# One gather of 8 KB rows from a joined table, and weights made slot by slot, in a transformer block with retrieved experts

## The chip, the cores and the metric

The kernel runs on one core of one Trainium2 chip. The metric is the device time of one execution in microseconds. The kernel before took 1817.38 us as the median of three runs (1799.12 to 1818.28).

## The reference

One block works on 512 tokens of width 1024, all in float32. The first part normalizes x with a shift and a scale made from c, projects it, runs a pooling mixer on half of the channels and an attention with 8 heads and top-k key selection on the other half, and adds the output projection to x. The last part is what the change touches, a retrieval of single-neuron experts:

```python
# per block of 128 tokens: xb (128, 1024)
q = (xb @ wq).reshape(128, 8, 2, 128)
s = einsum('thpd,hpnd->thpn', q, sub_keys)        # two halves of 128 keys per head
s1, i1 = top_k(s[:, :, 0], 16); s2, i2 = top_k(s[:, :, 1], 16)
cand = s1[..., :, None] + s2[..., None, :]        # 256 candidates per head
top_s, pos = top_k(cand, 16)                      # 16 experts per head, 128 per token
eid = take(i1 * 128 + i2, pos)                    # of 16384 experts
g = softmax(top_s)
a = gelu(einsum('td,thkd->thk', xb, u_tab[eid]))  # dot with the expert's U row
out = einsum('thk,thkd->td', g * a, v_tab[eid])   # weighted sum of the V rows
```

Every token needs 128 rows of U and 128 rows of V, each of 1024 float32 (4 KB). For 512 tokens these are 131072 rows, 537 MB.

## The kernel before

The tokens lie in four tiles of 128, one token to a partition. The program is written out by hand for each engine: it has no planner, and semaphores order the engines. It first makes the modulation, the projections, keys and values of all tokens (up to some 250 us). Then the work of a tile is cut into 71 **front pieces** (`front_piece(j, i)`, one function on PE, one on ACT and one on DVE, each with its share of piece i): pieces 0 to 9 score the keys, 10 to 26 select them (`MAX8` and `MATCH_REPLACE8` on DVE), 27 to 38 are the heads (logits and transposes on PE, bias and minimum on DVE, exponential and copy on ACT), 39 to 49 the output projection and the second normalization, 50 to 70 the expert queries and the selection of experts (`top_of_blocks`, `top_sums` and `pick` on DVE). Tile 0's first 59 pieces (`SPLIT`) run alone.

After that comes the **ring**, one loop over 512 slots (4 tiles times 128 experts per token). In slot s POOL gathers one U row per token into one of four U buffers (L509), with the slot's column of `eid` as row indices. DVE multiplies it with the token's row and sums (L1244, result in `dots`). After 16 slots ACT does gelu on the 16 dots (L917) and DVE multiplies with the gates (L1252). Sixteen slots behind the U row, POOL gathers the V row of the same expert into one of four V buffers (L513), ACT makes a diagonal matrix of the 128 weights from the identity (L923, four buffers), and PE adds diagonal times V rows to the accumulator in two halves (L752). Each half is 2 of the 4 `MATMUL` rows of a slot in the trace, as float32 takes two passes. After a tile's 128th slot DVE multiplies the accumulator with the gate row and adds it to x (L1261, L1262), SP stores it, and PE may start the next tile's sum (`fin_ready`).

The front pieces of the next tile stand between the slots, at the same s on every engine (L355 to L365: `behind[s]`; a piece's place follows from `WEIGHT`). POOL runs only the gathers in this part, in order: U of slot s, then V of slot s - 16. It waits for `experts_ready` once in 32 slots, for `u_used` or `v_used` of the slot four back in that ring, and once for `qi_done`, since the V buffers hold the projections' input `hT` until then. SP loads the next tile's inputs and the query weights meanwhile.

## Time and profile before

| | |
|---|---|
| median of three runs (lowest to highest) | 1817.38 us (1799.12 to 1818.28) |
| span of the profiled execution | 1806.2 us, 16138 instructions |
| PE busy | 1432.6 us (79%), granted clock 0.959 |
| DVE busy | 1156.9 us (64%) |
| ACT busy | 342.7 us (19%) |
| POOL busy | 1176.6 us (65%) |
| bytes moved | 602.47 MB, mean 334 GB/s |
| gathers | 1024, 79.3% of the 16 DMA engines' span |

The profile gives for the profiled execution its span alone, from the first to the last instruction; the median of the runs is 11.2 us more. Busy times are unions of the instructions of one engine. Matmuls overlap, so PE's busy time is not PE at its peak. "DMA share" is the mean busy share of the 16 DMA engines in a stretch; it can come out a little over 1. The idle time named beside an instruction is what its engine waited ahead of it, with what released it; "issue" is idle time in which the profile shows no such cause.

### The profile page before, as it was taken

Reading aid. Unit: us, or ns where it says so; the run is one execution under the profiler, and the core shown is the slowest. Engines: PE = TensorE matmul, PEld = TensorE weight load, DVE = VectorE, ACT = ScalarE, POOL = GpSimd, SP = SyncE. Lnnn points to the kernel's source line nnn. Section 1 sums busy time; section 2 is a strip of 40 time slices with the busy share of each in tenths; the row PEclk is TensorE's granted clock in tenths of the full one; section 3 lists DMA queues with packets and bytes.
Section 4 is the critical chain, followed back from the end, with each engine's and each line's share of the span. In section 5 each row is a group of like instructions: output and inputs, shape, how many; then the busy total and the mean of one; then the engine's idle time right before and its main releaser. Section 6 shows DMA issues by size and latency. Waiting matters only on the chain.

```text
span 1806.2 us, 16138 instructions
## 1 busy us (share of the span) xinstructions
PE 1432.6 (79%) x4357; PEld 682.0 (38%) x4357; DVE 1156.9 (64%) x2900; ACT 342.7 (19%) x817; POOL 1176.6 (65%) x1042
## 2 busy tenths in 40 slices
PE   2985887586789897878988986879989876777777
PEld 2452345342234454223434542224445532222223
DVE  6578835677765589776554887775557885444441
ACT  3111111111232211123211211214121111111111
POOL 0045302777777777777777776777777777777773
PEclk8997888799999999999999998999999989999999
DMA  9753444999999999999999999999999999999996
GB/s 340 269 209 106 155 160 155 323 383 363 332 382 359 361 332 363 353 364 410 369 361 377 365 345 343 346 364 368 364 381 382 342 337 365 384 379 396 406 409 242
DMA packets 179712, 602.47 MB, mean 334 GB/s; under 512 B 18456, under 2 KB 20584, under 8 KB 179624
## 3 DMA queue, kind: packets, MB, share of 16 engines
q0 software_dynamic: 147456, 536.94, 79.3%
q1 hardware_dynamic: 29416, 61.63, 9.4%
q10 hardware_dynamic: 2752, 2.88, 0.4%
q8 instruction: 36, 0.59, 0.1%
q14 instruction: 52, 0.43, 0.1%
HBM read 596.27 MB, written 4.98 MB: 333 GB/s over the span
## 4 chain that ended last, share of the span: by engine, by line
issue 32%; POOL 30%; DMA 17%; PE 11%; DVE 9%; POOLq 0%; SPq 0%; ACT 0%; DVEq 0%; ACTq 0%
POOL ring L498 30%; DMA ring<-in_peer_v,eid 10%; DMA ring<-in_peer_u,eid 6%; PE A L574 5%; PE acc L752 3%; DVE wq_sb L989 2%; PE A L681 1%; DVE ring L1244 1%; DVE small L955 1%; DMA wq_sb<-in_ada_w 1%; PE B L719 1%; DVE small L952 0%; DVE small L954 0%; DVE small L1046 0%; PE T L541 0%
## 5 line engine op out<-in xcount | busy, mean ns | idle before, releaser
L752 PE MATMUL acc<-ring,diag 128*128 128x512 f32 x2048 | 992.6, 617 | 279.0 <-DMA ring<-in_peer_v,eid 164.5
L1244 DVE SCALAR_TENSOR_TENSOR ring<-ring,front 128x1024 f32<-128x1024 f32 x512 | 621.5, 1224 | 468.2 <-DMA ring<-in_peer_u,eid 467.2
L498 POOL DMA_INDIRECT ring<-in_peer_v,eid x512 | 582.7, 1138 | 201.4 <-issue 98.8
L498 POOL DMA_INDIRECT ring<-in_peer_u,eid x512 | 530.4, 1036 | 271.3 <-issue 148.4
L752 PEld LDWEIGHTS acc<-ring,diag 128*128 128x128 f32 x2048 | 364.1, 193 | 829.0 <-issue 541.2
L923 ACT ACTIVATE diag<-cst,wts 128x128 f32<-128x128 f32 x512 | 188.3, 396 | 587.4 <-PE acc L752 513.6
L719 PEld LDWEIGHTS B<-front,wq_sb 128*128 128x128 f32 x1024 | 125.3, 196 | 36.5 <-issue 21.1
L719 PE MATMUL B<-front,wq_sb 128*128 128x128 f32 x1024 | 126.5, 279 | 15.2 <-DMA wq_sb<-in_peer_wq 15.2
L478 POOL TENSOR_TENSOR wq_sb<-wq_sb,modc 128x4096 f32<-128x4096 f32 x2 | 14.0, 7010 | 90.1 <-DMA wq_sb<-in_ada_w 90.1
L574 PE MATMUL A<-ring 128*128 128x512 f32 x128 | 59.3, 621 | 1.2 <-DVE ring L1009 1.2
L574 PE MATMUL A<-front,ring 128*128 128x512 f32 x128 | 57.6, 604 | 0.0
L989 DVE SCALAR_TENSOR_TENSOR wq_sb<-wq_sb,modc 128x256 f32<-128x256 f32 x84 | 50.9, 682 | 0.0
L917 ACT ACTIVATE gel<-dots 128x16 f32<-128x16 f32 x32 | 6.9, 216 | 200.8 <-DVE ring L1244 200.7
L1244 DVE DVE_READ_ACCUMULATOR ring<-ring,front 128x1 f32 x512 | 42.1, 82 | 0.0
L574 PEld LDWEIGHTS A<-ring 128*128 128x128 f32 x128 | 25.2, 201 | 31.1 <-issue 30.0
L886 ACT ACTIVATE gates<-gates 128x32 f32<-128x32 f32 x16 | 3.7, 229 | 174.2 <-DVE gates L1203 174.2
L574 PEld LDWEIGHTS A<-front,ring 128*128 128x128 f32 x128 | 24.3, 195 | 27.6 <-issue 27.6
L854 ACT ACTIVATE pr<-lg,small 128x128 f32<-128x128 f32 (+3 forms) x32 | 18.0, 562 | 73.9 <-DVE small L1124 72.3
L681 PE MATMUL A<-wout_sb,tile_in 128*128 128x512 f32 x64 | 31.1, 634 | 0.0
L681 PE MATMUL A<-wout_sb,attT 128*128 128x512 f32 x64 | 28.7, 594 | 0.7 <-ACT attT L871 0.7
L490 POOL TENSOR_TENSOR wout_sb<-wout_sb,wk 128x4096 f32<-128x4096 f32 x1 | 8.9, 8937 | 30.6 <-ACT wout_sb L827 30.6
L532 PE MATMUL acc<-ones,wq_sb 128*128 128x1 f32 x64 | 11.4, 299 | 20.6 <-DVE wq_sb L989 20.6
(178 smaller groups left out, 1056.5 us busy)
## 6 DMA issues: line engine op xcount, KB each, us to landing
wq_sb<-in_ada_w SPq DMA_DIRECT2D x8, 2048.0 KB, 10.9
wq_sb<-in_peer_wq SPq DMA_DIRECT2D x4, 2048.0 KB, 14.8
ring<-in_peer_u,eid POOLq DMA_INDIRECT x512, 6.3
ring<-in_peer_v,eid POOLq DMA_INDIRECT x512, 6.3
ring<-in_ada_w SPq DMA_DIRECT2D x2, 2048.0 KB, 12.9
front<-in_ada_w SPq DMA_DIRECT2D x2, 2048.0 KB, 14.2
ring<-in_w_in SPq DMA_DIRECT2D x2, 2048.0 KB, 8.3
front<-in_w_in SPq DMA_DIRECT2D x2, 2048.0 KB, 10.3
```

Of the source, the lines that this page charges most:

```text
L478: nc.gpsimd.tensor_tensor(w, w, scol.unsqueeze(2).broadcast_to([P, KT, 512]), ALU.mult).then_inc(pool_step, 1)
L498: pool.indirect_dma_start(buf[s % NB], None, table, bass.IndirectOffsetOnAxis(ap=eid[:, j % 2, r:r + 1], axis=0),).then_inc(landed[s % NB] ...
L532: last = mm(modcol[:, 4 * a + b:4 * a + b + 1], partial[:, a % 2, b * P:(b + 1) * P], ones[:, 0:1], start=True, stop=True)
L574: last = mm(o, mine, every, start=(k == 0), stop=(k == KT - 1))
L681: last = mm(A[half][:, :], src, wout_sb[:, k, half * 512:(half + 1) * 512], start=(k == 0), stop=(k == KT - 1))
L719: last = mm(B[1][:, b * P:(b + 1) * P], wq_sb[:, g, k, b * P:(b + 1) * P], h2T[:, k * P:(k + 1) * P], start=(k == 0), stop=(k == KT - 1))
L752: last = mm(acc[half][:, :], diag[:, m % NB, :], vbuf[m % NB][:, half * 512:(half + 1) * 512], start=(r == 0), stop=(r == SLOTS - 1))
L854: fn(pr[:, h % 2, 0:W], lg[:, h % 2, 0:W], ACT.Exp, bias=mn8[:, h:h + 1], scale=-1.0, accum_out=rs8[:, h:h + 1]).then_inc(expd, 1)
L923: fn(diag[:, m % NB, :], ident, ACT.Copy, scale=wts[:, q % 2, k:k + 1]).then_inc(diag_ready, 1)
L955: step(after().scalar_tensor_tensor(out=t, in0=t, scalar=-0.5, in1=var, op0=ALU.mult, op1=ALU.mult))
L989: ins = v.scalar_tensor_tensor(out=o, in0=w[:, k, cut], scalar=scol[:, k:k + 1], in1=o, op0=ALU.mult, op1=ALU.add)
L1244: v.scalar_tensor_tensor(out=buf, in0=buf, scalar=1.0, in1=front[:, 1 + j % 2, :], op0=ALU.mult, op1=ALU.mult, accum_out=dots[:, n % 2, k: ...
```

## The change

The host joins U and V into one table whose row holds an expert's U row and then its V row (8 KB). One gather per slot fetches both into one of five buffers of 8 KB per partition (`place` lays them over the ten rows of `ring`, so that the first three don't touch `hT`). The lag of 16 slots between U and V is gone: in slot s DVE makes the dot, ACT gelu of that one column, the product with the gate and the diagonal (two buffers instead of four), and PE its matmuls. `dots`, `gel` and `wts` have four columns in place of two blocks of 16. The pieces' places move by five slots, the close of a tile stands in DVE's order two slots after the tile's last slot instead of 16, and to make room `attT` moves into `prT`, one half of `gate1` into `score`, and the descriptors' scratch memory is halved.

```diff
@@ -37,7 +37,8 @@
 PH = 8
 PK = 16
 SLOTS = PH * PK
-NB = 4
+NB = 5
+DB = 4
 
 
 
@@ -80,7 +81,7 @@
 
 
 def hymba_block(nc, x, c, ada_w, ada_b, norm1_g, w_in, pool_w, pool_scale, pool_out_g, q_norm_g,
-                k_norm_g, attn_out_g, w_out, norm2_g, peer_wq, peer_subkeys, peer_u, peer_v, const,
+                k_norm_g, attn_out_g, w_out, norm2_g, peer_wq, peer_subkeys, peer_uv, const,
                 out):
     spill = nc.dram_tensor("spill", (NT, 3, P, SEQ), F32).ap()
 
@@ -105,7 +106,6 @@
         skT = sb("skT", [P, 16, P])
         tile_in = sb("tile_in", [P, 3, SEQ])
         front = sb("front", [P, 4, D])
-        attT = sb("attT", [P, 512])
         gate2 = sb("gate2", [P, D])
         odd_x = sb("odd_x", [P, D])
         cst = sb("cst", [P, NCST])
@@ -127,10 +127,10 @@
         csel = sb("csel", [P, 2, 32])
         eid = sb("eid", [P, 2, SLOTS], U32)
         gates = sb("gates", [P, 2, SLOTS])
-        dots = sb("dots", [P, 2, PK])
-        gel = sb("gel", [P, 2, PK])
-        wts = sb("wts", [P, 2, PK])
-        diag = sb("diag", [P, NB, P])
+        dots = sb("dots", [P, DB])
+        gel = sb("gel", [P, DB])
+        wts = sb("wts", [P, DB])
+        diag = sb("diag", [P, 2, P])
 
         A = [bank("A0"), bank("A1")]
         T = [bank("T0"), bank("T1")]
@@ -140,9 +140,12 @@
         ident = cst[:, C_ID:C_ID + P]
         xts = [front[:, 0, :], odd_x[:, :]]
         h2T = front[:, 3, :]
-        hT = ring[:, NB:2 * NB, :].rearrange("p a n -> p (a n)").rearrange("p (k t) -> p k t", k=KT)
-        ubuf = [ring[:, b, :] for b in range(NB)]
-        vbuf = [ring[:, NB + b, :] for b in range(NB)]
+        attT = prT[:, 1, :]
+        hT = ring[:, 4:8, :].rearrange("p a n -> p (a n)").rearrange("p (k t) -> p k t", k=KT)
+        place = [8, 0, 2, 4, 6]
+        uvbuf = [ring[:, b:b + 2, :].rearrange("p a n -> p (a n)") for b in place]
+        ubuf = [ring[:, b, :] for b in place]
+        vbuf = [ring[:, b + 1, :] for b in place]
 
 
         room = wq_sb[:, :, :, :].rearrange("p g k n -> p (g k n)")
@@ -165,7 +168,7 @@
         normed = prT
         pooled_sb = lg[:, 0, :]
         pool_n = lg[:, 1, :]
-        gate1 = [wk[:, :], attT[:, :]]
+        gate1 = [wk[:, :], score[:, :]]
 
         ones = sb("ones", [P, P])
 
@@ -193,8 +196,7 @@
         kidx_twice = sem("kidx_twice")
         qi_saved = [sem(f"qi_saved{b}") for b in range(2)]
         spilled = [sem(f"spilled{b}") for b in range(3)]
-        u_landed = [sem(f"u_landed{b}") for b in range(NB)]
-        v_landed = [sem(f"v_landed{b}") for b in range(NB)]
+        uv_landed = [sem(f"uv_landed{b}") for b in range(NB)]
 
         rowsT_ready = sem("rowsT_ready")
         cols_ready = sem("cols_ready")
@@ -359,9 +361,9 @@
         for j in range(1, NT):
             for n in range(PIECES):
                 if j == 1 and n < SPLIT:
-                    s_at = 58 + (SLOTS - 3 - 58) * sum(WEIGHT[:n]) // sum(WEIGHT[:SPLIT])
+                    s_at = 58 + (SLOTS - 8 - 58) * sum(WEIGHT[:n]) // sum(WEIGHT[:SPLIT])
                 else:
-                    s_at = SLOTS * j - 3 + SLOTS * (sum(WEIGHT[:n]) - sum(WEIGHT[:SPLIT])) // sum(WEIGHT)
+                    s_at = SLOTS * j - 8 + SLOTS * (sum(WEIGHT[:n]) - sum(WEIGHT[:SPLIT])) // sum(WEIGHT)
                 behind.setdefault(s_at, []).append((j, n))
 
         block = ctx.enter_context(nc.Block())
@@ -490,27 +492,20 @@
                 nc.gpsimd.tensor_tensor(w, w, gate1[half].unsqueeze(1).broadcast_to([P, KT, 512]),
                                         ALU.mult).then_inc(wout_gated, 1)
 
-            def gather(table, buf, landed, used, s):
-                if s >= NB:
-                    pool.wait_ge(used, s - NB + 1)
-                    pool.wait_ge(landed[s % NB], 16 * (s // NB))
-                j, r = divmod(s, SLOTS)
-                pool.indirect_dma_start(
-                    buf[s % NB], None, table,
-                    bass.IndirectOffsetOnAxis(ap=eid[:, j % 2, r:r + 1], axis=0),
-                ).then_inc(landed[s % NB], 16)
-
             pool.wait_ge(projected, ITEMS)
             pool.wait_ge(partial_ready[1], 6)
-            for s in range(NT * SLOTS + PK):
-                if s < NT * SLOTS:
-                    if s % (2 * PK) == 0:
-                        pool.wait_ge(experts_ready, s // (2 * PK) + 1)
-                    gather(peer_u[0], ubuf, u_landed, u_used, s)
-                if s == PK:
+            for t in range(NT * SLOTS):
+                j, r = divmod(t, SLOTS)
+                if t % (2 * PK) == 0:
+                    pool.wait_ge(experts_ready, t // (2 * PK) + 1)
+                if t == 3:
                     pool.wait_ge(qi_done, 4)
-                if s >= PK:
-                    gather(peer_v[0], vbuf, v_landed, v_used, s - PK)
+                if t >= NB:
+                    pool.wait_ge(v_used, t - NB + 1)
+                pool.indirect_dma_start(
+                    uvbuf[t % NB], None, peer_uv[0],
+                    bass.IndirectOffsetOnAxis(ap=eid[:, j % 2, r:r + 1], axis=0),
+                ).then_inc(uv_landed[t % NB], 16)
 
 
         @block.tensor
@@ -738,8 +733,8 @@
                 front_piece(0, i)
                 for b in QI_BEHIND.get(i, ()):
                     qi_block(b)
-            for s in range(NT * SLOTS + PK):
-                m = s - PK
+            for s in range(NT * SLOTS):
+                m = s
                 if m >= 0:
                     j, r = divmod(m, SLOTS)
                     if r == 0 and j == 0:
@@ -747,9 +742,9 @@
                     if r == 0 and j >= 1:
                         pe.wait_ge(fin_ready, j)
                     pe.wait_ge(diag_ready, m + 1)
-                    pe.wait_ge(v_landed[m % NB], 16 * (m // NB + 1))
+                    pe.wait_ge(uv_landed[m % NB], 16 * (m // NB + 1))
                     for half in range(2):
-                        last = mm(acc[half][:, :], diag[:, m % NB, :], vbuf[m % NB][:, half * 512:(half + 1) * 512],
+                        last = mm(acc[half][:, :], diag[:, m % 2, :], vbuf[m % NB][:, half * 512:(half + 1) * 512],
                                   start=(r == 0), stop=(r == SLOTS - 1))
                     last.then_inc(v_used, 1)
                 for piece in behind.get(s, ()):
@@ -907,20 +902,17 @@
                 front_piece(0, i)
                 for b in QI_BEHIND.get(i, ()):
                     qi_block(b)
-            for s in range(NT * SLOTS + PK):
-                m = s - PK
-                n, k = divmod(s, PK)
-                if k == 0 and n >= 1:
-                    act.wait_ge(u_used, PK * n)
-                    if n >= 3:
-                        act.wait_ge(wts_ready, n - 2)
-                    fn(gel[:, (n - 1) % 2, :], dots[:, (n - 1) % 2, :], ACT.Gelu).then_inc(gelu_done, 1)
-                if m >= 0:
-                    q = m // PK
-                    act.wait_ge(wts_ready, q + 1)
-                    if m >= NB:
-                        act.wait_ge(v_used, m - NB + 1)
-                    fn(diag[:, m % NB, :], ident, ACT.Copy, scale=wts[:, q % 2, k:k + 1]).then_inc(diag_ready, 1)
+            for s in range(NT * SLOTS):
+                j, r = divmod(s, SLOTS)
+                at = s % DB
+                act.wait_ge(u_used, s + 1)
+                fn(gel[:, at:at + 1], dots[:, at:at + 1], ACT.Gelu).then_inc(gelu_done, 1)
+                act.wait_ge(gelu_done, s + 1)
+                fn(wts[:, at:at + 1], gel[:, at:at + 1], ACT.Copy, scale=gates[:, j % 2, r:r + 1]).then_inc(wts_ready, 1)
+                act.wait_ge(wts_ready, s + 1)
+                if s >= 2:
+                    act.wait_ge(v_used, s - 1)
+                fn(diag[:, s % 2, :], ident, ACT.Copy, scale=wts[:, at:at + 1]).then_inc(diag_ready, 1)
                 for piece in behind.get(s, ()):
                     front_piece(*piece)
 
@@ -1126,6 +1118,8 @@
                             scalar=3e38, op0=ALU.add, op1=ALU.min, accum_out=mn8[:, h:h + 1]), biased, n + 1)
                 elif i == END:
                     dve.wait_ge(pv_done, 8 * j + 8)
+                    if j == 0:
+                        dve.wait_ge(wout_gated, 2)
                     o3 = score[:, :].rearrange("p (h n) -> p h n", h=8)
                     sq = lg[:, 0, :]
                     step(after().reciprocal(rr8, rs8))
@@ -1233,25 +1227,16 @@
 
             for i in range(SPLIT):
                 front_piece(0, i)
-            for s in range(NT * SLOTS + PK + 1):
-                n, k = divmod(s, PK)
+            for s in range(NT * SLOTS + 1):
                 if s < NT * SLOTS:
                     j = s // SLOTS
-                    dve.wait_ge(u_landed[s % NB], 16 * (s // NB + 1))
-                    if k == 0 and n >= 2:
-                        dve.wait_ge(gelu_done, n - 1)
+                    dve.wait_ge(uv_landed[s % NB], 16 * (s // NB + 1))
+                    if s >= DB:
+                        dve.wait_ge(gelu_done, s - DB + 1)
                     buf = ubuf[s % NB]
                     v.scalar_tensor_tensor(out=buf, in0=buf, scalar=1.0, in1=front[:, 1 + j % 2, :], op0=ALU.mult,
-                                           op1=ALU.mult, accum_out=dots[:, n % 2, k:k + 1]).then_inc(u_used, 1)
-                if k == 0 and 1 <= n <= NT * PH:
-                    m = n - 1
-                    dve.wait_ge(gelu_done, m + 1)
-                    if m >= 2:
-                        dve.wait_ge(diag_ready, PK * (m - 1))
-                    h = m % PH
-                    v.tensor_tensor(wts[:, m % 2, :], gel[:, m % 2, :], gates[:, (m // PH) % 2, h * PK:(h + 1) * PK],
-                                    ALU.mult).then_inc(wts_ready, 1)
-                r = s - PK
+                                           op1=ALU.mult, accum_out=dots[:, s % DB:s % DB + 1]).then_inc(u_used, 1)
+                r = s - 2 if s < NT * SLOTS else s
                 if r >= SLOTS and r % SLOTS == 0:
                     j = r // SLOTS - 1
                     dve.wait_ge(v_used, SLOTS * (j + 1))
@@ -1269,7 +1254,7 @@
 
 
 _INS = ["x", "c", "ada_w", "ada_b", "norm1_g", "w_in", "pool_w", "pool_scale", "pool_out_g", "q_norm_g",
-        "k_norm_g", "attn_out_g", "w_out", "norm2_g", "peer_wq", "peer_subkeys", "peer_u", "peer_v"]
+        "k_norm_g", "attn_out_g", "w_out", "norm2_g", "peer_wq", "peer_subkeys", "peer_uv"]
 
 
 def kernel(**inputs):
@@ -1278,8 +1263,9 @@
     from concourse import mybir as _mybir
     from concourse.bass_utils import run_bass_kernel_spmd as _run
 
-    nc = _bacc.Bacc("TRN2", target_bir_lowering=False, num_devices=1, dynamic_dma_scratch_size=8192)
+    nc = _bacc.Bacc("TRN2", target_bir_lowering=False, num_devices=1, dynamic_dma_scratch_size=4096)
     arrays, args = {}, []
+    inputs["peer_uv"] = _np.concatenate([_np.asarray(inputs["peer_u"]), _np.asarray(inputs["peer_v"])], axis=-1)
     for name in _INS + ["const"]:
         a = constants() if name == "const" else _np.ascontiguousarray(inputs[name])
         arrays[f"in_{name}"] = a
```

## Rows read from the trace of the kernel before

**Rows 1.** The page: tenths busy in 40 slices; queues with packets, MB, share.

```profile
POOL 0045302777777777777777776777777777777773
...
DMA  9753444999999999999999999999999999999996
...
q0 software_dynamic: 147456, 536.94, 79.3%
q1 hardware_dynamic: 29416, 61.63, 9.4%
```

**Rows 2.** Busy time by stretch; the first row names the columns.

```profile
core 0: us, PE busy (x) PEld busy (x) DVE busy (x) ACT busy (x) POOL busy (x), PEclk, DMA share, GB/s
1154.70:1211.50 56.80, 38.78 (x81) 13.54 (x80) 45.50 (x90) 9.20 (x22) 44.90 (x40) 1.00 0.98 363
1211.50:1266.10 54.60, 52.63 (x180) 24.98 (x180) 28.59 (x56) 19.25 (x46) 41.14 (x39) 1.00 0.97 366
1266.10:1336.40 70.30, 60.82 (x150) 26.02 (x149) 40.65 (x91) 11.58 (x30) 52.21 (x50) 0.98 0.98 364
1336.40:1402.30 65.90, 62.70 (x267) 37.08 (x267) 43.39 (x116) 12.72 (x32) 50.06 (x49) 1.00 1.00 388
1402.30:1497.80 95.50, 76.33 (x254) 38.56 (x252) 80.75 (x266) 17.91 (x42) 70.75 (x62) 0.95 0.95 341
1497.80:1767.00 269.20, 194.86 (x399) 67.75 (x400) 124.99 (x209) 39.95 (x105) 206.14 (x199) 1.00 1.01 391
1767.00:1806.20 39.20, 31.75 (x70) 12.22 (x68) 4.09 (x7) 6.42 (x17) 13.14 (x14) 0.98 0.64 219
```

**Rows 3.** The timeline, 1699 to 1703 us: start, us, engine, instruction, idle before.

```profile
1699.65 0.94 POOL L498 DMA_INDIRECT ring<-in_peer_v,eid  x1 [0.31 <-issue]
1699.87 1.23 DVE L1244 SCALAR_TENSOR_TENSOR ring<-ring,front 128x1024 f32<-128x1024 f32 x1 [1.33 <-DMA ring<-in_peer_u,eid]
1700.76 0.40 ACT L923 ACTIVATE diag<-cst,wts 128x128 f32<-128x128 f32 x1 [2.16 <-PE acc L752]
1700.89 1.01 POOL L498 DMA_INDIRECT ring<-in_peer_u,eid  x1 [0.30 <-issue]
...
1701.25 1.95 PE L752 MATMUL acc<-ring,diag 128*128 128x512 f32 x4 [0.60 <-ACT diag L923]
...
1702.21 0.94 POOL L498 DMA_INDIRECT ring<-in_peer_v,eid  x1 [0.30 <-issue]
```

**Rows 4.** The page, costliest groups: the gathers (busy, mean ns, idle before).

```profile
L498 POOL DMA_INDIRECT ring<-in_peer_v,eid x512 | 582.7, 1138 | 201.4 <-issue 98.8
L498 POOL DMA_INDIRECT ring<-in_peer_u,eid x512 | 530.4, 1036 | 271.3 <-issue 148.4
```

**Rows 5.** Busy time by stretch in the ring's first part, columns as in rows 2.

```profile
301.00:336.60 35.60, 10.26 (x61) 9.27 (x59) 24.31 (x65) 1.77 (x2) 18.72 (x16) 0.67 0.93 342
336.60:459.60 123.00, 93.23 (x264) 42.05 (x264) 88.24 (x252) 23.80 (x56) 91.95 (x86) 0.96 0.97 362
...
475.00:518.80 43.80, 29.05 (x61) 10.12 (x60) 32.67 (x82) 8.02 (x19) 34.35 (x32) 1.00 0.96 358
518.80:554.80 36.00, 34.36 (x114) 15.97 (x113) 19.38 (x43) 14.26 (x41) 27.89 (x27) 1.00 1.00 383
```

**Rows 6.** The timeline of POOL: its first gather.

```profile
295.72 1.11 POOL L498 DMA_INDIRECT ring<-in_peer_u,eid  x1 [87.39 <-DVE eid L1230]
```

**Rows 7.** Groups of ACT by shape, 1211.5 to 1266.1 us: busy, mean ns, idle before.

```profile
L854 ACT ACTIVATE pr<-lg,small 128x512 f32<-128x512 f32 x8 | 5.8, 722 | 26.7 <-DVE small L1124 26.6
L864 ACT ACTIVATE prT<-T 128x512 f32<-128x512 f32 x8 | 4.7, 586 | 5.8 <-PE B L662 5.8
L854 ACT ACTIVATION_READ_ACCUMULATOR pr<-lg,small 128x1 f32 x8 | 1.5, 186 | 0.0
L917 ACT ACT_TABLE_LOAD x1 | 1.3, 1283 | 0.0
...
L917 ACT ACTIVATE gel<-dots 128x16 f32<-128x16 f32 x1 | 0.2, 216 | 0.0
```

**Rows 8.** Busy time in one stretch, the dots' line alone.

```profile
1402.30:1497.80 95.50, 36.05 (x62) 0.95 0.95 341
```

**Rows 9.** The chain of waits, 1767 to 1806 us: start, us, what.

```profile
1791.40 4.98 DMA ring<-in_peer_v,eid
...
1796.52 3.83 PE acc L752 x8
...
1800.37 0.71 DVE acc L1261
```

## The prediction, made before the changed kernel was run

> **What bounds the kernel now.** I read the page's slices first: from about 300 us on the transfers are at 9 tenths in every slice but the last, and POOL mostly at 7 [rows 1]. So the stretch of the experts (slot 0's dot at 301 us, slot 511's at 1767 us) is 81% of the span, and the question is who sets its pace of 2.86 us per slot. The queue table comes next [rows 1]: nearly all bytes are gathers, one gather is 128 packets of 4 KB. Then I cut the last third of the trace at the dots of slots 293, 313, 332, 356, 380, 410 and 511, that is at the ends of the next tile's kinds of front pieces: top-k, heads, output projection, queries (first half), queries and experts (second half), then no pieces at all, then the tail [rows 2]. The stretches hold 20, 19, 24, 24, 30 and 101 slots. The reader is to see three different limits: beside heads and queries PE is busy 52.6 of 54.6 and 62.7 of 65.9 us; beside the experts' selection DVE is busy 80.8 of 95.5; and where there are no pieces, 2.67 us per slot with no engine above POOL's 77%, but the DMA share 1.01. The timeline of that last stretch [rows 3] settles it: a pair of gathers every 2.56 us, and POOL in it 0.94 + 1.01 us busy and twice 0.3 us of issue, with no wait for a buffer. So POOL (2.55) and the transfers (1.05 MB in 2.56 us, 409 GB/s) are bound together. Over the whole run the gathers average 1.14 and 1.04 us instead of 0.94 [rows 4]: many start while a dot is on DVE and end only after it.
>
> **The change, part by part.** All is against this execution's span of 1806.2 us; the median of the runs shown is 1817.4, so 11.2 us lie around the span, and I add them at the end.
>
> POOL: of 1024 gathers 512 remain, 1.24 us each (gather and issue) if the cost is per row index: POOL is no limit any more. The trace has no gather of 8 KB rows. Bounds: one costs 0.94 us (as now) or two together 1.88 (if it goes by bytes); even 1.88 + 0.3 is under 2.5. I take 0.94, since 128 row indices are what both have.
>
> Transfers: bytes stay. A packet of the 2 KB queue moved 61.63 MB in 9.4% of 16 engines, 22.7 GB/s an engine; the 4 KB gathers 23.4 [rows 1]. Doubling once brought 3%; doubling again brings at least 0 and at most another 3%: a slot's floor is 2.49 to 2.56 us, I take 2.5.
>
> The cycle of one of five buffers: POOL to landed, 5.0 us for 0.5 MB [rows 9], 1.3 less queueing but 1.25 more bytes, say 5.1; dot 1.23 + 0.08; gelu 0.22 [rows 7], the gate's multiplication, now on ACT and as small, 0.2; diagonal 0.40; four matmuls 1.96 [rows 3]; five hand-overs of some 0.06 to 0.1, read between ACT's end and PE's start in [rows 3]: 9.6, and up to 0.5 if a gather starts behind a dot. Five buffers at 2.5 give 12.5, so 2.5 to 3 us of slack. Before, dots and matmuls ran 16 slots apart on four buffers each; now a late piece on DVE, ACT or PE holds the same buffers. A DVE piece of selection is (80.8 - 36.1) / 9 = 5.0 us [rows 2, 8]; it makes the next dot 5.0 + 1.3 - 2.5 = 3.8 us late, about what slack plus the queued gather hide. Alone it costs 0 to 1.3; I take 0.5.
>
> Added waits: ACT waits for its own gelu and product (0.06 us each, the hand-over above; its diagonal and the pieces stand behind); ACT may be two diagonals ahead of PE, not four; DVE may be four dots ahead of gelu, not a block of 16, which binds only in ACT's long slots. The product leaves DVE, one small operation per 16 slots: 0.
>
> Now the stretches, us saved (-) or lost (+):
> - Head. The first 16 slots took 35.6 us [rows 5] because only U was fetched. They moved 342 GB/s x 35.6 us = 12.2 MB, of which some 17 gathers are 8.9; 3.3 MB are weights, x and queries that SP sends in the same time. Now it is 17 slots at 2.5 us, 8 us for SP's loads and 3 of first latency: 53 from the first gather at 295.7 us [rows 6], against 41. **+12**.
> - Slots 16 to 57: 123.0 us for 42 slots [rows 5] become 42 x 2.5 = 105, plus 7 for eight selections and three places where ACT follows PE. **-11**.
> - Top-k pieces: 2.84 and 2.92 us per slot [rows 2, 5]. DVE needs 1.3 for the dot and 1.4 for a piece ((45.5 - 20 x 1.3) / 14), PE only 1.96. At 2.6 these two give -5 and -5; for the tile between I take -2, so as not to count its better luck twice. **-12**.
> - Heads. Here ACT takes the place. It now does gelu in every slot, so each softmax piece needs the table of Exp and then Gelu's again: 2 x 1.28 + 0.72 + 0.19 + the copy 0.59 = 4.06 us [rows 7] on top of 0.9 for gelu, gate and diagonal. Eight such pieces in 12 slots: 8 x 4.06 + 12 x 0.9 = 43.3 us, against 12 x 54.6 / 19 = 34.5 now [rows 2]; less 3 of slack, +6. With 384 columns I take the same, +7; for the first of the three, packed into 13 slots that now take 36.0 us [rows 5], +10. **+23**.
> - Output projection: PE is busy 60.8 of 70.3 us, in four lumps of (60.8 - 24 x 1.96) / 4 = 3.4 us beside the slots; both kernels queue behind them. 0.
> - Queries and experts: after each of four query copies ACT must reload Gelu (1.28) and do gelu and gate before the next diagonal; PE waits 1.5 us longer, **+6** over three tiles. In the second half DVE's 80.8 us for 30 slots is 2.7; today 3.18 with POOL in the way; at 3.1 less the tile's close, **-9**. The close (4 operations of 0.70 us) [rows 9] now stands before PE's first matmul of the next tile as it did; its 5 us of idle PE stay.
> - First pieces of a tile: **-2**.
> - Slots 410 to 510: 269.2 / 101 = 2.67 [rows 2] become 2.53. **-14**.
> - Tail: 39.2 us [rows 2], PE working off 16 slots [rows 9]. Now one slot (1.3 + 1.1 + 1.9), the close 2.9 and the store 3 remain, 11. **-28**.
>
> Sum: 12 - 11 - 12 + 23 + 6 - 9 - 2 - 14 - 28 = -35, a span of 1771, 1782 with what lies around it; 2% under the median. The table in DRAM and the moved buffers (attT, gate1) cost nothing: POOL has gated both halves of W_out 87 us before its first gather [rows 6], so DVE's new wait for that is met. The pieces come five slots earlier, still behind slots whose gathers wait for nothing of theirs.
>
> Two rules of the skill. The stretch without pieces moves 391 GB/s, its best part 409 [rows 2, 3]. The Trainium skill, DMA: Bandwidth & Descriptors, section Specifications, puts the HBM limit of one core at about 358 GB/s. By that rule a slot could not go under 2.93 us and only the tail would be won; by the trace it already went under. The same page, section SWDGE vs HWDGE vs iDMA, prefers packets of up to 4096 B; if the 8 KB row is cut at that size, my floor is 2.56 and the sum ends some 13 us later.
>
> **The rivals.**
> - *A, slower: the one chain has too little slack.* Place: the five buffers, in every stretch with pieces. For it: all engines' lumps now add up in one cycle; PE has only 0.5 us per slot to catch up, and DVE's and PE's loads (2.7) stand close to the floor. Against: each lump alone fits. It decides when slack falls under the 3.8 us of a selection by 2 or more (a gather of 1.9 us, or ACT's small operations at 0.4 instead of 0.2). Price: about 13 lumps of DVE or PE per tile, 45 in all, 2.0 us instead of 0.5: +68, and the heads' +23 becoming +35: 1862.
> - *B, no change: transfers or PE are the bound anyway.* For it: DMA share 0.95 to 1.0 in all stretches, PE full in two. Then POOL's relief brings nothing (drop -11, -12, -9, -14, -2) and head, ACT and tail give 12 + 23 + 6 - 28 = +13: 1830; without ACT's 29 (if Gelu and Exp collide less), 1801. The 358 GB/s rule ends here too.
> - *C, the row is still two descriptors.* POOL 2.2 of 2.56 us: 1795, still faster by a per cent.
> - *D, a large gain.* The pieces hide as before and each stretch comes to its busiest engine: heads 0 instead of +23, and 20 more saved elsewhere: 1739.
>
> **How the numbers follow.** Forecast 0.38, A 0.24, B 0.20, C 0.10, D 0.08. This kernel's runs spread over 1%, so faster and slower mean more than that. Faster: 0.34 of the forecast, 0.09 of C, D: 0.51. Within 1% (1799 to 1836): 0.18 of B and the edges of the forecast and C: 0.23. Slower: A and the rest of B: 0.26. The likeliest case's own range is 1750 to 1805. The range for 8 in 10 takes D's near end and most of A: 1735 to 1860.
>
> **What would show it.** POOL under 45% busy with idle ended by PE's matmul; q0 with 65536 packets (not 131072) of data beside 8192 small ones; about 1.0 DMA share and 2.5 us per slot after slot 410; a tail under 12 us; some 80 table loads instead of 38 and ACT the releaser of PE beside the heads. A pace of 2.7 or more without pieces would break the floor; DVE idle for landings beside a DMA share under 0.9 in the selection stretches would mean rival A.

## The result, and the profile of the changed kernel

The changed kernel is **slower by 1.2%**: 1828.22 us (median of four runs, 1824.89 to 1838.41) against 1808.25 us for the kernel before in the same rounds (1798.64 to 1818.28). The ratio is 1.012, with a 95% interval from 1.0078 to 1.0161. The forecast was 1782 us, faster by 2%; the time lies in the range given (1735 to 1860), and the sign is wrong.

The profiled execution of the changed kernel took 1826.9 us, with a span of 1825.1. So only 1.8 us lie around a span. I had set the span of one execution (1806.2) beside the median of others (1817.4) and called the difference of 11.2 us "what lies around it"; the other 9.4 were the spread between executions. Span against span, the forecast was 1771 and 1825.1 came: 54 us were missed.

The page of the changed kernel, first the data queue (packets, MB, share of 16 engines' span), then the groups (busy us, mean ns | idle us before, what ended most of it), last the gathers' line among the DMA issues (us from issue to landing, median):

```profile
q0 software_dynamic: 73728, 536.90, 75.2%
...
L747 PE MATMUL acc<-ring,diag 128*128 128x512 f32 x2048 | 1021.1, 635 | 265.0 <-ACT diag L915 258.7
L1237 DVE SCALAR_TENSOR_TENSOR ring<-ring,front 128x1024 f32<-128x1024 f32 x512 | 620.7, 1223 | 460.5 <-DMA ring<-in_peer_uv,eid 458.7
L505 POOL DMA_INDIRECT ring<-in_peer_uv,eid x512 | 543.8, 1062 | 1057.2 <-PE acc L747 953.0
...
L909 ACT ACTIVATE gel<-dots 128x1 f32<-128x1 f32 x512 | 102.9, 201 | 672.6 <-DVE ring L1237 671.6
L915 ACT ACTIVATE diag<-cst,wts 128x128 f32<-128x128 f32 x512 | 205.5, 401 | 110.7 <-PE acc L747 95.6
L911 ACT ACTIVATE wts<-gel,gates 128x1 f32<-128x1 f32 x512 | 150.8, 295 | 16.6
...
L909 ACT ACT_TABLE_LOAD x40 | 51.3, 1283 | 1.1 <-ACT odd_x L896 0.4
...
L849 ACT ACT_TABLE_LOAD x24 | 30.8, 1283 | 0.6 <-PE T L648 0.2
...
ring<-in_peer_uv,eid POOLq DMA_INDIRECT x512, 7.9
```

Much of it is what was foretold. The queue has 65536 packets of 8192 bytes beside the 8192 small ones, so an 8 KB row goes as one packet. A gather of 8 KB rows costs POOL 1062 ns, as one of 4 KB rows did [rows 4], and POOL now idles for 953 us until PE's matmuls give a buffer back. The ring loads ScalarE's table 40 times, for Gelu, and the softmax pieces 24 times, for Exp; with 15 and 1 on other lines these are 80, where the kernel before had 38. Three rows speak against the forecast. PE waited 258.7 us for ACT's diagonals, DVE 458.7 us for landings, and a gather lands 7.9 us after its issue, where I had taken 5.1. In the kernel before the median was 6.3 for a gather of half the size.

The busy times by stretch of the changed kernel, in the columns of rows 2. The slots are, in this order: 0 to 16; 16 to 58; 78 to 91 (heads); 293 to 313 (top-k); 313 to 332 (heads); 380 to 410 (selection of experts); 410 to 511 (no pieces); the tail.

```profile
302.00:365.10 63.10, 38.49 (x121) 20.19 (x120) 24.38 (x66) 15.71 (x50) 15.56 (x17) 0.84 0.87 338
365.10:492.80 127.70, 100.29 (x264) 46.09 (x263) 88.16 (x250) 45.79 (x137) 44.76 (x43) 0.88 0.87 340
549.70:600.80 51.10, 39.11 (x124) 18.18 (x123) 23.61 (x58) 38.10 (x76) 12.71 (x14) 1.00 0.82 311
1214.10:1263.60 49.50, 40.22 (x82) 13.69 (x82) 40.86 (x80) 21.20 (x64) 19.02 (x19) 1.00 1.01 414
1263.60:1322.30 58.70, 53.98 (x190) 26.94 (x189) 31.32 (x66) 43.09 (x91) 18.30 (x18) 1.00 0.90 340
1461.30:1557.30 96.00, 76.47 (x223) 37.78 (x223) 76.22 (x230) 35.95 (x101) 32.64 (x30) 0.88 0.88 330
1557.30:1814.90 257.60, 200.90 (x404) 68.79 (x403) 124.53 (x202) 90.73 (x303) 99.02 (x99) 0.99 1.00 410
1814.90:1825.10 10.20, 3.85 (x8) 1.24 (x8) 3.92 (x6) 0.90 (x3) 0.00 (x0) 0.85 0.13 52
```

Set beside rows 2 and 5, cut at the dots of the same slots, with the other stretches of the same two traces ("three": the sum over three tiles):

```
stretch (slots)                      before    after   change   forecast
start to slot 0's dot                 301.1    302.0     +0.9       0
head, 0-16                             35.5     63.1    +27.6     +12
16-58                                 123.0    127.7     +4.7     -11
first pieces, three                                      +7.5      -2
top-k, three                                            -16.5     -12
heads, 78-91                           36.0     51.1    +15.1     +10
heads, 185-204                         50.8     57.5     +6.7      +7
heads, 313-332                         54.5     58.7     +4.2      +6
output projection, three                                 -0.6       0
queries, first half, three                               +9.5      +6
second half, selection, three         288.0    288.3     +0.3      -9
no pieces, 410-511                    269.2    257.6    -11.6     -14
tail                                   39.2     10.2    -29.0     -28
sum                                  1806.2   1825.1    +18.9     -35
```

The rows named after pieces have a flaw. The pieces of the changed kernel stand up to five slots earlier, and both kernels are cut here at the places of the one before. So a "heads" row of the changed kernel ends in the output projection, and the first heads are counted under "top-k". With each kernel cut at its own pieces, the same two traces give these us per slot:

```
                      before   after
first pieces            3.10    3.36
top-k                   2.76    2.50
heads                   2.78    3.06
output projection       2.92    3.03
queries, first half     2.83    2.91
second half, selection  3.24    3.35
no pieces               2.67    2.55
```

Cut so, the three tiles' heads take 159.3 us for 52 slots against 147.5 for 53, a loss of 12 us and not of 26, and the selection loses 10 us (298.2 against 288.0) and not 0.3. The total does not depend on the cut; how it divides between neighbouring kinds of pieces does.

The stretches in which one engine or the transfers are plainly the bound came out as forecast: 2.55 us per slot without pieces at a DMA share of 1.00, and a tail of 10.2 us. What missed, by the rows of the table, is the head (16 us), slots 16 to 58 (16), the first pieces (9.5), the selection (9) and the queries (3.5). In three of the stretches shown, 16 to 58, the selection and (partly) the heads, the DMA share is 0.82 to 0.90, and in the first two no engine is full either. That looks like time bound by a chain and no longer by a resource; the experiments below test it.

### The profile page after: what moved, and what is told of

Same layout as the page of the kernel before. It is cut to its first block, busy times and chain, and to the rows that moved or that the text cites. A ratio compares the mean times of both kernels' runs of the same rounds, so it can differ in the third digit from the quotient of the medians.

```text
span 1825.1 us, 16047 instructions
## 1 busy us (share of the span) xinstructions
PE 1464.7 (80%) x4357; PEld 697.8 (38%) x4357; DVE 1152.0 (63%) x2868; ACT 660.4 (36%) x1851; POOL 607.3 (33%) x530
## 4 chain that ended last, share of the span: by engine, by line
PE 36%; DMA 28%; DVE 17%; ACT 10%; issue 7%; POOL 1%; SPq 0%; DVEq 0%; ACTq 0%
DMA ring<-in_peer_uv,eid 26%; PE acc L747 21%; PE A L569 5%; DVE ring L1237 4%; PE B L714 3%; PE A L676 3%; DVE wq_sb L981 2%; ACT diag L915 2%; ACT L909 2%; ACT wts L911 2%; ACT L849 1%; ACT gel L909 1%; POOL ring L505 1%; DMA wq_sb<-in_peer_wq 1%; PE acc L728 1%
## 5 line engine op out<-in xcount | busy, mean ns | idle before, releaser
L747 PE MATMUL acc<-ring,diag 128*128 128x512 f32 x2048 | 1021.1, 635 | 265.0 <-ACT diag L915 258.7
L1237 DVE SCALAR_TENSOR_TENSOR ring<-ring,front 128x1024 f32<-128x1024 f32 x512 | 620.7, 1223 | 460.5 <-DMA ring<-in_peer_uv,eid 458.7
L505 POOL DMA_INDIRECT ring<-in_peer_uv,eid x512 | 543.8, 1062 | 1057.2 <-PE acc L747 953.0
L747 PEld LDWEIGHTS acc<-ring,diag 128*128 128x128 f32 x2048 | 377.7, 198 | 831.2 <-ACT diag L915 479.1
L909 ACT ACTIVATE gel<-dots 128x1 f32<-128x1 f32 x512 | 102.9, 201 | 672.6 <-DVE ring L1237 671.6
L915 ACT ACTIVATE diag<-cst,wts 128x128 f32<-128x128 f32 x512 | 205.5, 401 | 110.7 <-PE acc L747 95.6
L911 ACT ACTIVATE wts<-gel,gates 128x1 f32<-128x1 f32 x512 | 150.8, 295 | 16.6
L1116 DVE CUSTOM_DVE_ANT_0 lg<-bias,A 128x128 f32<-128x128 f32 (+3 forms) x32 | 15.6, 487 | 54.8 <-PE A L636 54.5
L569 PEld LDWEIGHTS A<-front,ring 128*128 128x128 f32 x128 | 24.7, 198 | 28.2 <-issue 28.2
L676 PE MATMUL A<-wout_sb,prT 128*128 128x512 f32 x64 | 28.7, 594 | 0.7 <-ACT prT L866 0.7
L636 PE MATMUL A<-keysT,tile_in 64*128 64x128 f32 (+3 forms) x64 | 26.8, 509 | 1.9 <-DVE small L1116 1.9
```

The costliest lines, as they stand in the source:

```text
L505: pool.indirect_dma_start(uvbuf[t % NB], None, peer_uv[0], bass.IndirectOffsetOnAxis(ap=eid[:, j % 2, r:r + 1], axis=0),).then_inc(uv_land ...
L569: last = mm(o, mine, every, start=(k == 0), stop=(k == KT - 1))
L636: mm(A[h % 2][:, 0:W], qT[o:o + HD, (h // 2) * P:(h // 2 + 1) * P], keysT[o:o + HD, h // 2, 0:W], start=True, stop=True).then_inc(logits, 1)
L676: last = mm(A[half][:, :], src, wout_sb[:, k, half * 512:(half + 1) * 512], start=(k == 0), stop=(k == KT - 1))
L747: last = mm(acc[half][:, :], diag[:, m % 2, :], vbuf[m % NB][:, half * 512:(half + 1) * 512], start=(r == 0), stop=(r == SLOTS - 1))
L909: fn(gel[:, at:at + 1], dots[:, at:at + 1], ACT.Gelu).then_inc(gelu_done, 1)
```

## The experiments

The theories, with the letters that the expectations use. **C**: the cycle of one buffer (issue, landing, dot, gelu, product, diagonal, matmuls, free again) takes as long as five buffers last, so every lump of work is lost in full. **T**: in the heads' stretches the loads of ScalarE's table (Gelu, Exp, Gelu) are the bound. **W**: in the selection's stretches ACT stands in its wait for DVE (the exponential of the gates), and the slots' gelu stand behind it. **H**: in the head PE comes late to slot 0 because a piece of tile 0 stands in its order in front of it, and the buffers stay full meanwhile; its rival is that the head is bound by the bytes it has to move.

### The head: PE's wait for the query weights

What H rests on, in the timeline of the changed kernel (start, us busy, engine, instruction, idle before). POOL's fifth and sixth gathers:

```profile
304.74 0.94 POOL L505 DMA_INDIRECT ring<-in_peer_uv,eid  x1 [0.30 <-issue]
325.97 0.94 POOL L505 DMA_INDIRECT ring<-in_peer_uv,eid  x1 [20.30 <-PE acc L747]
```

PE's instruction in the same time:

```profile
320.45 3.53 PE L714 MATMUL B<-front,wq_sb 128*128 128x128 f32 x16 [16.33 <-DMA wq_sb<-in_peer_wq]
```

POOL fills the five buffers and stops for 20.30 us. PE does not take slot 0, as it stands in piece 58 of tile 0, waiting 16.33 us for a part of `wq_sb` that SP loads. The kernel before has the same wait of PE, but there PE was 16 slots behind and had nothing to do in that time:

```profile
318.59 7.84 PE L719 MATMUL B<-front,wq_sb 128*128 128x128 f32 x48 [15.16 <-DMA wq_sb<-in_peer_wq]
```

The run moves the projection half of piece 58 in PE's order behind slot 5.

```diff
             for i in range(SPLIT):
+                only = "score" if i == SPLIT - 1 else None
                 front_piece(0, i)
...
                     last.then_inc(v_used, 1)
+                if s == 5:
+                    only = "project"
+                    front_piece(0, SPLIT - 1)
+                    only = None
                 for piece in behind.get(s, ()):
```

> Undoes nothing of the change. On PE alone, the projection half of tile 0's piece 58 (16 matmuls that need the third part of the query weights, landed at about 320 us) moves from before slot 0 to behind slot 5's matmuls; its score half stays. Theory H (the head is long because the first matmul of the ring stands behind PE's wait for these weights, and five buffers fill meanwhile): slots 0 to 5 are matmul'd from 306 us on, POOL's idle of 20.3 us before the sixth gather falls under 5, slot 16's dot comes 12 to 18 us earlier than 365 us, and the whole run is 12 to 18 us shorter than the changed kernel (1826.9): about 1812. Rival HD (the transfers of 17 MB and SP's 3.3 MB set the head): slot 16's dot moves by less than 4 us, 1823 to 1829.

Measured: 1822.23 us against 1808.94, ratio 1.0097 (1.0063 to 1.0132). PE's wait for the weights and the head's busy times:

```profile
331.00 3.78 PE L715 MATMUL B<-front,wq_sb 128*128 128x128 f32 x16 [8.35 <-DMA wq_sb<-in_peer_wq]
```

```profile
301.60:358.80 57.20, 40.18 (x121) 20.68 (x120) 24.54 (x66) 15.94 (x50) 17.01 (x17) 0.88 0.93 368
```

PE now works slots 0 to 5 while it would have waited, and the head falls from 63.1 to 57.2 us, by 6 and not by all that PE had lost. The reason stands in the first row: the weights are there only at 331.00, where in the changed kernel they were there at 320.45. SP issued the load at the same time in both (303.3 and 302.8); it took 17.1 us there and 28.2 here, and 8.5 in the run with a single buffer further below. So the load is slower the more gathers run beside it, and PE's earlier work sets gathers free. So H is half right: PE's place in the order costs something, and behind it stand the bytes (368 GB/s now, at a share of 0.93). The time of the whole run fell by 6 us too, where 12 to 18 were expected, but the intervals of the two ratios overlap (this one, and 1.0078 to 1.0161 for the changed kernel).

### The selection: ACT's wait for DVE

The exponential of a group's gates is moved one piece later, so that ACT finds DVE done.

```diff
-                    if b == 3 and g >= 1:
-                        act.wait_ge(gate_in, 4 * j + g)
-                        g2 = gates[:, j % 2, 32 * (g - 1):32 * g]
+                    if b == 0 and g >= 2:
+                        act.wait_ge(gate_in, 4 * j + g - 1)
+                        g2 = gates[:, j % 2, 32 * (g - 2):32 * (g - 1)]
```

> The changed kernel with ACT's exponential of the gates one piece later: in the slot of the pick on DVE, which needs it last, instead of in the slot of top_sums on DVE, whose end it waits for. The same instructions in all. Theory W (where experts are selected the loss is ACT's same-slot wait for DVE, then the reload of Gelu's table, ahead of the next slot's diagonal): the wait of L881 for DVE (2.4 us each) goes, PE idles about 2 us less in 12 to 16 places, 20 to 30 us shorter than the changed kernel: 1797 to 1807. Rival L (the loads of DVE and PE in these stretches are the limit, with 3.0 and 3.2 us per slot whatever the order): under 6 us, 1821 or more. If DVE now waits for ACT in pick instead, the time doesn't move either, and DVE's waits would show it.

Measured: 1819.48 us, ratio 1.0093 (1.0056 to 1.013). The head, which now begins at 317.7, and slots 380 to 410:

```profile
317.70:365.20 47.50, 36.78 (x109) 17.91 (x108) 24.41 (x65) 14.25 (x48) 14.15 (x15) 0.94 0.95 387
1455.30:1551.80 96.50, 76.74 (x233) 38.73 (x232) 75.95 (x229) 36.43 (x101) 32.90 (x31) 0.89 0.89 327
```

ACT's waits (us in total, times, longest), the first two lines in the changed kernel, the third in this run:

```profile
ACT gates L881 <- DVE gates L1197: 46.4, 16, 11.0
ACT prT L888 <- PE B L714: 22.8, 8, 6.5
ACT prT L888 <- PE B L714: 76.1, 16, 8.4
```

The wait for DVE is gone from the trace, and the selection still takes 96.5 us (95.9 in the changed kernel): **W falls**, as far as it names this wait. ACT does not stand less, however: in the same pieces it now waits for PE's query projections, 53 us more than before. Whether a version in which ACT waits for neither would be faster was not tried.

The run's span is 7.5 us shorter, in many stretches by at most 4 us each, and the intervals of the two ratios overlap. One thing can be read from the head. Since the gates of tile 0 come later, so does the first gather, and the dot of slot 0 starts at 317.7 and not at 302.0; slot 16 is there at 365.2 all the same (365.1). In the head the first 16 us of gathering were worth nothing.

### The heads: the table loads

The ring takes Exp in place of Gelu, as the softmax pieces do. The output is another one; what the run leaves out is the change of table.

```diff
-                fn(gel[:, at:at + 1], dots[:, at:at + 1], ACT.Gelu).then_inc(gelu_done, 1)
+                fn(gel[:, at:at + 1], dots[:, at:at + 1], ACT.Exp).then_inc(gelu_done, 1)
```

> The changed kernel with Exp in place of Gelu in the ring: the output is another one, but ACT needs no table switch (77 loads of 1.283 us in the changed kernel). Theory T (the loads are what the heads lose, 15.1, 6.7 and 4.2 us against the kernel before, and part of the loss beside selection): the three stretches of heads give back 20 to 30 us, selection 5 to 15 more; 30 us shorter in all, near 1797. Rival S (ACT's longer chain of three small operations per slot and the tight ring cost it, not the loads): under 10 us shorter, the first heads' stretch stays over 46 us (51.1 now, 36.0 before).

Measured: 1794.39 us, ratio 0.992 (0.9886 to 0.9955). Slots 16 to 58, 78 to 91 and 313 to 332:

```profile
362.80:488.30 125.50, 97.06 (x264) 44.90 (x263) 88.06 (x250) 38.07 (x128) 42.62 (x43) 0.92 0.91 351
545.20:584.60 39.40, 37.07 (x123) 17.50 (x121) 23.74 (x60) 17.75 (x60) 12.84 (x13) 1.00 1.00 388
1243.00:1296.90 53.90, 51.05 (x184) 25.92 (x184) 31.88 (x66) 24.82 (x74) 18.03 (x18) 1.00 0.97 367
```

With a single table load the three heads' stretches take 39.4, 52.7 and 53.9 us instead of 51.1, 57.5 and 58.7: 21 us of the 25 that the span loses. Between slots 78 and 91 ACT's busy time falls from 38.1 to 17.8 us and the DMA share rises from 0.82 to 1.00. **T is confirmed** for the heads, and as both runs have their pieces at the same slots, their rows can be set beside each other. Slots 16 to 58 hardly move (125.5 for 127.7).

### The number of buffers

C says what each buffer more or less brings; five experiments belong to it, two of them in the sections after this one. Four buffers first:

```diff
-NB = 5
+NB = 4
...
-        place = [8, 0, 2, 4, 6]
+        place = [0, 2, 4, 6]
...
-                if t == 3:
+                if t == 2:
                     pool.wait_ge(qi_done, 4)
```

> The changed kernel with four fused buffers instead of five. It measures the slack. Theory C (one buffer's cycle is 9.6 to 10.1 us, so five leave 2.5 us): four leave none; without pieces a slot takes 2.5 to 2.6 us as 10.1 / 4 is 2.5, and each late piece of DVE, ACT or PE costs its full lateness; the stretches with pieces grow by 0.3 to 0.5 us per slot, in all 100 to 180 us: 1930 to 2010. Rival L (loads of the engines, not buffers, set the stretches with pieces): 1830 to 1870. A stretch without pieces well over 2.6 would say that the cycle is longer than I worked out.

Measured: 2037.55 us, ratio 1.1293 (1.1218 to 1.1368). Slots 380 to 410 and 410 to 464:

```profile
1597.90:1708.60 110.70, 77.78 (x230) 37.77 (x230) 76.45 (x229) 35.99 (x101) 30.43 (x31) 0.89 0.81 295
1708.60:1881.20 172.60, 114.16 (x216) 39.76 (x215) 66.63 (x108) 48.53 (x162) 58.94 (x54) 0.94 0.90 330
```

Here the forecast's own sum breaks. By it, a cycle of 9.6 us on four buffers gives 2.4 us per slot, so the stretch without pieces should have stayed at the floor of 2.5. It takes 172.6 / 54 = 3.20 us per slot (3.05 in slots 464 to 511), with the transfers at 0.90. Times four, the cycle is 12.2 to 12.8 us. Landing alone is 7.6 of that in the median of all slots. The whole run took 28 us more than the upper end of what was expected.

Six buffers. The place for the sixth is made by dropping one load of 2 MB of query weights, so the last quarter of the queries uses the third's. The output is another one, with as many matmuls and gathers as before:

```diff
-NB = 5
+NB = 6
...
+        for more in (room[:, 12288:14336],):
+            uvbuf.append(more)
+            ubuf.append(more[:, 0:D])
+            vbuf.append(more[:, D:2 * D])
...
-            load_wq(3)
...
+                if t == 5:
+                    for b in range(3):
+                        pool.wait_ge(spilled[b], 16 * len(stage_plan[b::3]))
+                    item_left(pool, ITEM.index(("wi", 0)))
+                    pool.wait_ge(modcol_ready, 12)
...
-                            pe.wait_ge(wq_in[g], 16)
+                            pe.wait_ge(wq_in[min(g, 2)], 16)
...
-                        for k in range(KT):
-                            last = mm(B[1][:, b * P:(b + 1) * P], wq_sb[:, g, k, b * P:(b + 1) * P],
+                        for k in range(KT):
+                            last = mm(B[1][:, b * P:(b + 1) * P], wq_sb[:, min(g, 2), k, b * P:(b + 1) * P],
```

> The changed kernel with six fused buffers. To make room it leaves work out: the last quarter of the expert queries is computed with the third quarter's weights, whose own load (2 MB, once, before the ring) is dropped; the sixth buffer lies in the place that becomes free. All counts of instructions in the ring stay. Theory C (a buffer's cycle is 12.2 to 12.6 us and not 9.6, since four buffers gave 3.1 us per slot without pieces; so five have no slack and every late piece costs its lateness): six give 2.5 us of slack, which is what I predicted with; the selection stretches (slots 16 to 58, 252 to 282, 380 to 410) fall from 127.7, 98.6 and 95.9 us by 6 to 10 each, all stretches with pieces together by 40 to 60: 1770 to 1790. Rival L (the engines' loads in these stretches are the limit): under 15 us shorter.

Measured: 1759.17 us, ratio 0.9715 (0.9662 to 0.9767), 69 us under the changed kernel. Slots 16 to 58, 78 to 91, 380 to 410 and 410 to 464:

```profile
361.00:477.80 116.80, 93.94 (x263) 44.41 (x263) 87.90 (x248) 44.67 (x134) 45.42 (x42) 0.93 0.95 380
531.60:584.90 53.30, 42.12 (x124) 19.06 (x123) 23.54 (x60) 38.09 (x76) 14.03 (x14) 0.94 0.83 316
1406.90:1496.80 89.90, 74.76 (x232) 38.42 (x231) 75.90 (x229) 35.66 (x101) 33.03 (x30) 0.89 0.92 355
1496.80:1632.00 135.20, 109.03 (x223) 37.66 (x222) 66.59 (x108) 48.90 (x163) 57.71 (x56) 1.00 1.01 421
```

Seven buffers, the seventh in the same place:

```diff
-NB = 6
+NB = 7
...
-        for more in (room[:, 12288:14336],):
+        for more in (room[:, 12288:14336], room[:, 14336:16384],):
```

> As the run with six buffers, with a seventh, which also takes the rest of the dropped weights' place; the same work is left out. Theory C: 5 us of slack hide a single late piece (3.8 us) whole; another 10 to 20 us below six buffers, near the engines' own loads. Rival L: as the changed kernel within 15 us. If six already bring all, seven add under 5.

Measured: 1721.49 us, ratio 0.9517 (0.946 to 0.9574), 107 us under the changed kernel. The output is again another one. The same stretches:

```profile
362.00:469.90 107.90, 92.07 (x264) 44.49 (x263) 87.74 (x250) 45.20 (x134) 44.05 (x42) 0.94 1.01 419
522.10:575.10 53.00, 42.79 (x126) 19.80 (x124) 23.34 (x60) 38.36 (x77) 14.36 (x15) 0.94 0.87 327
1365.60:1454.50 88.90, 75.76 (x240) 39.26 (x239) 75.51 (x232) 35.33 (x103) 35.70 (x31) 0.90 0.93 361
1454.50:1589.30 134.80, 108.88 (x223) 37.75 (x222) 66.63 (x109) 48.90 (x163) 57.90 (x56) 1.00 1.01 422
```

**C is confirmed, and is larger than I expected.** Slots 16 to 58 take 127.7, 116.8 and 107.9 us with five, six and seven buffers; 107.9 / 42 is 2.57 us per slot at a DMA share of 1.01, so what I had forecast for five (112) needs six or seven. Slots 252 to 282 take 98.6, 95.8 and 90.3. The heads between slots 78 and 91 stay at 53.0, with ACT busy 38.4 of them: there more buffers do nothing, and T is a second cause beside C. The dropped load of 2 MB has no part in the 107 us. In the changed kernel it had landed at 239.6 us, long before the first gather at 296.4, and slot 0's dot starts at 302.3 and 305.1 us in these two runs, no earlier than its 302.0. The head falls as well, from 63.1 to 58.7 and 56.9 us, which fits further buffers that are filled while PE waits. The time to landing grows with the number of buffers too (in the median of all slots 7.6, 7.9, 9.3, 10.0 us for four to seven).

### One link less in the chain

ACT makes the diagonal of the gate ahead of the dot and multiplies it with gelu afterwards, so that the product leaves the chain.

```diff
-        diag = sb("diag", [P, 2, P])
+        diag = sb("diag", [P, 3, P])
...
+                if s >= 3:
+                    act.wait_ge(v_used, s - 2)
+                fn(diag[:, s % 3, :], ident, ACT.Copy, scale=gates[:, j % 2, r:r + 1]).then_inc(wts_ready, 1)
                 act.wait_ge(u_used, s + 1)
...
-                fn(wts[:, at:at + 1], gel[:, at:at + 1], ACT.Copy, scale=gates[:, j % 2, r:r + 1]).then_inc(wts_ready, 1)
                 act.wait_ge(wts_ready, s + 1)
-                if s >= 2:
-                    act.wait_ge(v_used, s - 1)
-                fn(diag[:, s % 2, :], ident, ACT.Copy, scale=wts[:, at:at + 1]).then_inc(diag_ready, 1)
+                fn(diag[:, s % 3, :], diag[:, s % 3, :], ACT.Copy, scale=gel[:, at:at + 1]).then_inc(diag_ready, 1)
```

> The changed kernel, the same output, with ACT's order turned: the diagonal of the gates is made before the dot is there (three diagonal buffers), and gelu's result scales it in place. Between a dot and its matmuls stand two operations of ACT instead of three. Theory C: the cycle is 0.33 us shorter (the product's 0.29 and its hand-over), so 45 late pieces cost 0.3 us less each, 10 to 18 us in all. Rival S: ACT is busier by 0.1 us per slot and in the heads' stretches nothing is won; -5 to +5 us.

Measured: 1813.1 us, ratio 1.0032 (0.9999 to 1.0066). Slots 16 to 58, 380 to 410 and 410 to 464:

```profile
360.10:483.30 123.20, 93.12 (x265) 43.42 (x264) 88.01 (x250) 46.99 (x137) 42.54 (x43) 0.96 0.90 357
1441.80:1534.30 92.50, 73.62 (x226) 36.80 (x225) 76.19 (x230) 36.36 (x101) 33.51 (x31) 0.91 0.91 346
1534.30:1669.70 135.40, 107.73 (x219) 36.86 (x218) 66.58 (x109) 48.38 (x162) 51.28 (x55) 1.00 1.01 421
```

From the start of a dot to the first matmul it is 1.96 us instead of 2.28. A third of a microsecond off a cycle of 12.5 brings 15 us in the median of the runs, and the two intervals do not overlap. The trace is of the fastest of ten executions (span 1797.0), so its stretches flatter the run: 4.5 us less in slots 16 to 58, 3.5 in the last selection, but 1.0 more in slots 252 to 282. The clean place is slots 410 to 464, with 3.8 us less and now 2.51 us per slot at a share of 1.01. The third diagonal buffer, which the run adds as well, is no part of that gain, since in the changed kernel ACT never waited there for PE to give a diagonal back. So where nothing but the ring runs, a shorter chain alone, with unchanged bytes, makes the slots shorter: C's second proof. In the stretches with pieces the chain and the third diagonal were not told apart.

### The cycle alone

All this says that the cycle is 12.5 us, but not whether my 5.1 us to landing was misread from the start. With a single buffer no other gather is in flight. The close of a tile stands right behind the next tile's first dot here, or the program would wait on itself.

```diff
-NB = 5
+NB = 1
...
-        place = [8, 0, 2, 4, 6]
+        place = [8]
...
-                r = s - 2 if s < NT * SLOTS else s
+                r = s
```

> The changed kernel with one fused buffer and the close of a tile before the next dot but one; the computation is the same. It measures one cycle by itself: nothing overlaps a gather. The prediction took 9.6 us for it, with 5.1 from POOL's start to landed for 1 MB; the trace of the changed kernel shows 7.6 there and 12.6 in all. Theory Q (the gather itself takes 5.1 us alone and the rest is the queue behind the other gathers in flight): landed 5.0 to 5.4 us after POOL's start, 10 us per slot without pieces, the run near 5.7 ms. Rival G (a gather of 8 KB rows needs 7 us and more even alone): 12 us per slot, the run near 6.7 ms.

Measured: 6410.67 us (one execution). One slot near the end of the run, and the time to landing:

```profile
6201.37 0.94 POOL L505 DMA_INDIRECT ring<-in_peer_uv,eid  x1 [10.87 <-PE acc L747]
6206.93 1.23 DVE L1237 SCALAR_TENSOR_TENSOR ring<-ring,front 128x1024 f32<-128x1024 f32 x1 [10.66 <-DMA ring<-in_peer_uv,eid]
...
6208.43 0.29 ACT L911 ACTIVATE wts<-gel,gates 128x1 f32<-128x1 f32 x1
6208.76 0.40 ACT L915 ACTIVATE diag<-cst,wts 128x128 f32<-128x128 f32 x1
...
6209.21 3.78 PE L747 MATMUL acc<-ring,diag 128*128 128x512 f32 x4 [8.12 <-ACT diag L915]
...
6213.27 0.94 POOL L505 DMA_INDIRECT ring<-in_peer_uv,eid  x1 [10.96 <-PE acc L747]
```

```profile
ring<-in_peer_uv,eid POOLq DMA_INDIRECT x512, 5.5
```

From POOL's start to the dot it is 5.56 us, to the first matmul another 2.28. The four matmuls take 3.78 us here, since PE idles 8.12 us per slot and its granted clock is 0.611 in the mean of the run, near the lower of its two levels (1.2 of 2.4 GHz); in the changed kernel they take 1.96. POOL starts again 0.28 us behind them. So a slot takes 11.9 us, which is why the run lies between the two times expected. With the 1.96 the cycle alone is 5.56 + 2.28 + 1.96 + 0.28 = 10.1 us.

So 5.1 was nearly right for an empty queue (5.5), and wrong for this ring, where other gathers are in flight. With the 7.9 us of the changed kernel the same sum is 12.4 us, and five buffers at 2.5 are 12.5. That these two agree proves nothing by itself. In a ring that runs evenly a cycle always lasts the number of buffers times the pace, because whatever a gather waits in the queue is counted in its landing. What decides is how the landing changes with the number of buffers where there are no pieces, from slot 410 on, with four, five, six and seven:

```profile
ring<-in_peer_uv,eid POOLq DMA_INDIRECT x99, 7.8
ring<-in_peer_uv,eid POOLq DMA_INDIRECT x99, 7.9
ring<-in_peer_uv,eid POOLq DMA_INDIRECT x82, 10.3
ring<-in_peer_uv,eid POOLq DMA_INDIRECT x70, 12.8
```

The sixth and the seventh buffer add 2.5 us each, which is one slot at the floor: there a gather waits for the transfers ahead of it, and this wait is slack. The fifth adds 0.1 us and brings the pace from 3.05 to 2.52 us per slot (slots 464 to 511). So with neighbours in flight the cycle needs 7.8 + 2.28 + 1.96 + 0.28 = 12.3 us, and five buffers have 0.2 us of slack or less, where I had 2.5 to 3. **The slack is practically zero.**

### What can be won without more buffers

Two versions with the reference's whole work. The first takes the late projection (behind slot 8 here, with the first pieces behind the ring's slots 9, 14 and 18), the late exponential of the gates except for tile 0's first group, and the early diagonal:

```diff
-        late_at = (6, 12, 18, 24, 28, 32, 36, 40, 44, 48, 52, 56)
+        late_at = (9, 14, 18, 24, 28, 32, 36, 40, 44, 48, 52, 56)
...
+                if s == 8:
+                    only = "project"
+                    front_piece(0, SPLIT - 1)
+                    only = None
...
-                    if b == 3 and g >= 1:
+                    late = g - 1 if b == 0 and (j, g) != (0, 2) else g if b == 3 and (j, g) == (0, 1) else 0
+                    if late >= 1:
```

> A version meant to be kept: the early diagonal, the gates' exponential one piece later (not for the first group, where it would hold up the first gather), and tile 0's late projection behind slot 8 with the next two pieces behind slots 9 and 14. Theory C with H: head -12, early diagonal -10 to -18, gates -5 against the changed kernel: 1792 to 1800, 0.5 to 1% under the kernel before (1809). Rival: the parts overlap in the same waits, and it ends at 1805 to 1815.

Measured: 1791.21 us, ratio 0.9909 (0.9877 to 0.9941) to the kernel before, whose median in these rounds was 1805.3. The head:

```profile
304.50:356.80 52.30, 39.62 (x122) 19.27 (x120) 24.58 (x65) 16.51 (x51) 18.31 (x17) 0.93 1.01 405
```

The head is down to 52.3 us at a DMA share of 1.01, which is the 53 of the forecast, now bound by its bytes. This version is **faster than both kernels**: by 0.9% than the one before, by 2% than the changed one. The second has, in addition, the close of a tile one slot earlier in DVE's order:

```diff
-                r = s - 2 if s < NT * SLOTS else s
+                r = s - 1 if s < NT * SLOTS else s
```

> The version of e9 with the close of a tile one slot earlier in DVE's order. PE's first matmul of the next tile waits for it, and with no slack that is lost time: a slot, 2.5 us, less at each of three closes. 5 to 7 us under e9's 1791 if that wait counts in full, and the same as e9 if DVE then waits as long for the last matmul.

Measured: 1789.26 us, ratio 0.9889 (0.985 to 0.9928).

```profile
304.30:353.20 48.90, 35.41 (x111) 16.95 (x110) 24.48 (x65) 16.45 (x51) 19.00 (x17) 0.97 1.02 416
```

The head is 3.4 us shorter in this trace, where nothing of it differs, which shows how far such a stretch varies from run to run; the spans of the two are 1791.4 and 1791.7, and the intervals overlap. So an earlier close is worth nothing that can be told apart.

## Why the prediction was wrong

**The step that failed** is the slack: "five buffers at 2.5 give 12.5, so 2.5 to 3 us of slack". Of the cycle's 9.6 us, all but the landing (4.5) was right: the runs show 2.28 + 1.96 + 0.28 = 4.52, with the product at 0.29 instead of 0.2 and smaller hand-overs. The landing of 5.1 was mis-sized: it is 7.8 to 7.9 in the ring without pieces. I took it from the last V gather of the kernel before [rows 9], which had nothing behind it, took 1.3 us off for queueing and added 1.25 for the larger row. Both of these corrections and the row itself are those of an emptying queue. (5.0 - 1.3 + 1.25 is 4.95, besides, and not 5.1.) The row to take was the median landing of all gathers of the kernel before, 6.3 us at a DMA share near 1, and then to ask how a queue with 1 MB per entry changes it. With 7.9 in the sum the slack is 0.1 us, and by my own criterion (slack under 3.8 by 2 or more) the case would have been rival A.

**Rival A** is what happened, but for the landing and not for the reasons listed (a gather at 1.9 us, or ACT's small operations at 0.4). The sign that the prediction gave for it is there: DVE idle for landings (458.7 us) beside a DMA share of 0.88 in the selection. Its price of 1862 was too high by 34 us: A put 68 us on 45 lumps and 12 more on the heads. By the table above all stretches with pieces together, slots 16 to 410, lost 31 us where the forecast had a gain of 5: 36 us against the forecast, less than half of A's 80.

**The second miss is the head.** Its +12 became +27.6. The bytes were counted rightly (53 us forecast; 52.3 and 48.9 in two runs with PE's order mended), but PE's wait for the weights in front of slot 0 was not in my list of added waits, though the trace of before has it: 15.2 us, hidden only by the lag of 16 slots. How the +27.6 divides between this wait, the slack and the bytes was not taken apart; mending PE's order and the chain together took it down to 52.3 us. I had costed the removal of this lag as free at every place other than the buffers.

**What was right.** The heads' mechanism, as the run with a single table shows: -21 us in their three stretches. Their size depends on the cut, +26.0 at the places of the kernel before and +12 at each kernel's own, beside a forecast of +23. Tail: -29.0 against -28. No pieces: 2.55 us per slot against 2.53, at a share of 1.00; the floor of 2.5 is there too, as two runs with more buffers show 2.50 (135.2 / 54 and 134.8 / 54 us). The floor needed a sixth buffer or a shorter chain, which the forecast did not know. Top-k: -16.5 against -12. POOL is busy 607.3 us, 33%, and its gathers are no limit at 1.06 us each. **Rival C is out**: 65536 packets are one per row. The Trainium skill, DMA: Bandwidth & Descriptors, section SWDGE vs HWDGE vs iDMA, prefers packets of up to 4096 B; the trace shows rows of 8192 B left whole, and they go as fast as or a little faster than 4 KB ones (2.50 us per slot against 2.56 in [rows 3], where POOL was as near to full as the transfers).

**Rival B** in its form of an outer limit is out as well. The stretch without pieces moves 410 GB/s in the changed kernel and 422 with seven buffers, for 135 us on end. The Trainium skill, DMA: Bandwidth & Descriptors, section Specifications, sets the HBM limit of one core at about 358 GB/s. These rows go 18% beyond it, as the rows of before did by 9%, so the measurement decides.

**The chances.** 0.38 on the forecast and 0.24 on A were given with the slack, which decides between them, resting on one row of the chain's end. The range was wide enough because A's price was in it; that the time fell inside it is no credit to the forecast's own sum.

**What stays open.** Why a gather lands 2.1 to 2.4 us later when others are in flight, even where the DMA share is 0.9 (four buffers), was not settled. It may be that gathers come in bunches and queue behind each other. Two things in the traces fit this. With four buffers the gathers of slots 470 to 494 start between 1.7 and 5.8 us apart. And in the changed kernel the median landing is 5.6, 5.9, 7.9 and 8.2 us for a gather that is issued while none, one, two or three of those before it are still on their way. The first pieces of tile 1 (slots 58 to 63) cost 3 to 4 us more than before in all variants, with no cause found. The selection's miss (9 us against the forecast by the table, 19 with each kernel cut at its own pieces) goes with the number of buffers (slots 252 to 282: 98.6, 95.8, 90.3 us), but which wait inside a piece makes it late was not taken apart.

## What to carry to other kernels

When two rings that run apart become one, write the whole cycle of a buffer and set it beside buffers times pace, and take the landing time from the queue when it is full, not from the last transfer of the chain; if the difference is under one lump of work, each lump is paid for. Then list every wait that the old lag hid, the first slot's above all. Fewer descriptors and an idle engine are worth little once the chain is the bound: here 570 us of POOL's time were saved and the kernel became slower, while 0.3 us off the chain gave back 15 us, and a sixth and a seventh buffer 69 and 38.

## What the runs showed of the hardware

- **Landing depends on what else is in flight.** A gather of 128 rows of 8 KB landed 5.5 us after its issue with no other gather in flight, and without pieces beside it 7.8, 7.9, 10.3 and 12.8 us after it in rings of four, five, six and seven buffers.
- **The size of the rows does not change POOL's cost.** 0.94 us for an undisturbed gather of 128 rows, at 4 KB [rows 3] as at 8 KB.
- **Small operations on ACT aren't small.** Gelu of one column takes 201 ns, the product with the gate, a copy of one column with a scale, 295 ns, three quarters of a whole 128x128 diagonal (401 ns).
- **TensorE's clock follows the pace.** In the run with one buffer PE idled 8 us between slots, the granted clock was 0.611 in the mean, near the lower level of 1.2 GHz, and four matmuls of 512 columns took 3.78 us instead of 1.96.
- **Gathers slow a load beside them.** SP's load of 2 MB of query weights took 8.5 us beside a ring of one buffer, 17.1 in the changed kernel, and 28.2 when PE took slots 0 to 5 first and so set their buffers free early.
